# One core, a two-layer hybrid decoder: GLA mask multiplied by half blocks, and small tasks of the attention stage put in another order

**Profiler page.** How to read it: one execution, slowest core, us unless ns; L and a number is a source line. 1 busy time by engine, 2 the same in 40 slices (tenths; PEclk the granted TensorE clock), 3 DMA queues, 4 the chain that set the end, 5 groups by cost and what they waited for, 6 DMA issues and landing times.

```text
span 1264.6 us, 17596 instructions
## 1 busy us (share of the span) xinstructions
PE 1238.2 (98%) x5924; PEld 967.1 (76%) x5924; DVE 754.1 (60%) x1231; ACT 526.9 (42%) x853; POOL 216.0 (17%) x139
## 2 busy tenths in 40 slices
PE   6999999999999999999999999999999999999998
PEld 5766776688888888888886668757888888888887
DVE  5689877654554544554756888685445445444444
ACT  5574347744214223234436644486442232332331
POOL 1122340021120110210521323300201102102002
PEclk9999999999999999999999999999999999999999
DMA  6221220033222322222222112201322222232233
GB/s 227 84 67 51 79 89 1 1 100 130 96 90 97 100 99 88 99 95 100 100 83 84 59 59 84 67 1 34 100 83 100 95 90 98 100 100 100 88 98 113
DMA packets 29999, 108.34 MB, mean 86 GB/s; under 512 B 3456, under 2 KB 3456, under 8 KB 29952
## 3 DMA queue, kind: packets, MB, share of 16 engines
q1 hardware_dynamic: 28800, 102.77, 24.3%
q0 software_dynamic: 720, 3.90, 0.8%
q10 hardware_dynamic: 432, 1.07, 0.3%
HBM read 105.64 MB, written 2.10 MB: 85 GB/s over the span
## 4 chain that ended last, share of the span: by engine, by line
PE 90%; DVE 4%; ACT 3%; issue 2%; DMA 1%; DVEq 0%; POOL 0%; ACTq 0%; POOLq 0%
PE bank L850 18%; PE bank L851 18%; PE bank L849 18%; PE bank L486 6%; PE bank L488 6%; PE bank L487 6%; PE bank L507 2%; PE bank L509 2%; PE bank L508 2%; PE bank L520 2%; PE bank L732 1%; PE bank L744 1%; DVE pb L1537 1%; PE bank L759 1%; DMA x<-in_x 1%
## 5 line engine op out<-in xcount | busy, mean ns | idle before, releaser
L904 ACT ACTIVATE wh<-raw 128x1024 fp32r<-128x1024 f32 x192 | 202.6, 1055 | 379.9 <-PE bank L851 246.3
L1211 DVE TENSOR_TENSOR wl<-raw,wh 128x1024 fp32r<-128x1024 f32 x156 | 242.5, 1555 | 73.5 <-ACT wh L904 73.5
L849 PE MATMUL bank<-hh,wl 128*128 128x512 f32 x512 | 200.0, 391 | 0.0
L849 PE MATMUL bank<-xmh,wl 128*128 128x512 f32 x512 | 199.3, 389 | 0.0
L851 PE MATMUL bank<-hl,wh 128*128 128x512 f32 x512 | 199.2, 389 | 0.0
L850 PE MATMUL bank<-xmh,wh 128*128 128x512 f32 x512 | 199.2, 389 | 0.0
L851 PE MATMUL bank<-xml,wh 128*128 128x512 f32 x512 | 199.2, 389 | 0.0
L850 PE MATMUL bank<-hh,wh 128*128 128x512 f32 x512 | 199.2, 389 | 0.0
L453 POOL TENSOR_TENSOR x<-x,rsb 128x512 f32<-128x512 f32 x63 | 83.3, 1321 | 589.2 <-DVE rsb L1627 589.2
L486 PE MATMUL bank<-xgh,wl 128*128 128x512 f32 x368 | 150.5, 409 | 11.6 <-DVE xgl L1219 11.6
L1616 DVE TENSOR_TENSOR sqb<-tf 128x512 f32<-128x512 f32 x64 | 44.3, 692 | 181.7 <-ACT hh L1179 181.7
(11 more groups left out here) (196 smaller groups left out, 1627.9 us busy)
## 6 DMA issues: line engine op xcount, KB each, us to landing
raw<-in_stream SPq DMA_DIRECT2D x192, 512.0 KB, 3.3
out_y<-x SPq DMA_DIRECT2D x8, 256.0 KB, 3.6
x<-in_x ACTq DMA_DIRECT2D x2, 512.0 KB, 7.8
x<-in_x POOLq DMA_DIRECT2D x2, 512.0 KB, 9.8
con<-in_consts POOLq DMA_DIRECT2D x1, 976.5 KB, 4.9
par<-in_params POOLq DMA_DIRECT2D x1, 916.0 KB, 4.9
par<-in_params POOLq DMA_DIRECT2D x1, 896.0 KB, 6.5
par<-in_params ACTq DMA_DIRECT2D x1, 20.0 KB, 2.4
```

The costliest lines, as they stand in the source:

```text
L849: pe.matmul(B.t[s][:], wl[:, s, n_block(k)], src_h[:, k], start=(k == 0), stop=False)
L904: act.activation(wh[:, s], raw[:, s], ACT.Copy).then_inc(hi_ready.sem, 1)
L1211: vec.tensor_tensor(wl[:, s], raw[:, s], wh[:, s], ALU.subtract).then_inc(lo_ready.sem, 1)
```

**Old kernel.**

| | before |
|---|---|
| device time, median of 3 runs | 1267.81 us (1266.41 to 2514.05) |
| the profiled execution: time / span | 1267.81 us / 1264.6 us |
| busy: TensorE / VectorE / ScalarE / GpSimd | 98% / 60% / 42% / 17% |
| chain that ended last | TensorE 90%, VectorE 4%, ScalarE 3% |
| granted TensorE clock | 1.00 in all 40 slices |
| 178 to 240 us, attention stage of the first layer | 62.0 us, TensorE busy 58.58 us |
| 807 to 869 us, the same stage of the second layer | 62.0 us, TensorE busy 58.66 us |

**Task.**

```python
h = rms_norm(x, attn_norm[l])
x = x + token_mix(h, pos, w_in[l], ..., w_out[l])
h = rms_norm(x, mlp_norm[l])
x = x + squared_relu_mlp(h, w_up[l], w_down[l])
```

```python
scores = jnp.where(causal, jnp.einsum('bnhcd,bnhsd->bnhcs', q_dec, k_inv), 0.0)
o_intra = jnp.einsum('bnhcs,bnhsv->bnhcv', scores, vc)
...
state, _ = decay * state + k_end^T v        # from chunk to chunk
o = o_intra + jnp.einsum('bnhcd,bnhdv->bnhcv', q_dec, s_prev)
```

**Modification.**

1. The GLA score mask (`masked_scores`) is applied to two quadrants of each 128x128 block, one instruction each, instead of to the whole block with one instruction. The other two quadrants are set to zero once a layer by a new GpSimd memset, and the constant mask is 64 columns wide instead of 128.
2. `gs0` and `gs1` leave banks 0 and 1 and are the first two in the rotation over banks 2, 3 and 6, so all that follows in the list `TURNING` moves by two places.
3. VectorE: `mask_max(j + LEAD)` comes before `masked_scores` in a step; `chosen` moves from steps 2, 4, 5 to steps 6, 8, 10; the gates of the second pair move from steps 13, 14 to 11, 12.
4. TensorE: the statistic `aost` is issued after weighing and logits in its step; at the end two blocks of `out1` instead of three are issued ahead of the last block of `out0`.
5. ScalarE: the copies of `gv0` and `gv1` follow the splitting of unit 23 instead of preceding it.

```diff
--- before.py
+++ after.py
@@ -71,7 +71,7 @@
 C_ROT = C_BLK + P
 C_EPS = C_ROT + ROPE
 C_GM = C_EPS + 1
-C_CAUSAL = C_GM + P
+C_CAUSAL = C_GM + CHUNK
 C_SCAN = C_CAUSAL + T
 C_COS = C_SCAN + T
 N_CONST = C_COS + T
@@ -100,12 +100,11 @@
 SCORE_SLOT = {2: 1}
 OUT_SLOT = {1: 0, 6: 1}
 STAT_SLOT = {j + 2 + half: 2 * pr + half for j, pr in OUT_SLOT.items() for half in range(2)}
-CHOSEN_SLOT = {2: 1, 4: 2, 5: 3}
-GATE_SLOT = {6: 0, 7: 1, 13: 2, 14: 3}
+GATE_SLOT = {j + 5 + hp: 2 * pr + hp for j, pr in OUT_SLOT.items() for hp in range(2)}
 
 
 N_MLA = H * TB
-TURNING = [f"lg{j}" for j in range(LEAD)]
+TURNING = ["gs0", "gs1"] + [f"lg{j}" for j in range(LEAD)]
 for _j in range(N_MLA):
     TURNING += [f"lg{_j + LEAD}"] if _j + LEAD < N_MLA else []
     TURNING += [f"gs{2 * SCORE_SLOT[_j] + i}" for i in range(2)] if _j in SCORE_SLOT else []
@@ -141,7 +140,7 @@
     + [("gk0", 1), ("mkst0", 6), ("mk1", 5), ("gk1", 0), ("mkst1", 7), ("mv0", 4)]
     + [("gg0", 1), ("mv1", 5), ("gg1", 0), ("gg2", 1), ("ketr0", 2), ("ketr1", 3), ("gg3", 0)]
     + [("gv0", 4), ("gv1", 5), ("gv2", 6), ("gv3", 7)]
-    + [("gs0", 0), ("gs1", 1)] + [(name, (2, 3, 6)[i % 3]) for i, name in enumerate(TURNING)]
+    + [(name, (2, 3, 6)[i % 3]) for i, name in enumerate(TURNING)]
     + [("inc00", 4), ("inc01", 5), ("inc10", 7), ("inc11", 1)]
     + [(f"go{h}", 7 * (h % 2)) for h in range(GLA_H)]
     + [(f"pt{j}", 4 + j % 2) for j in range(N_ATT)]
@@ -319,7 +318,7 @@
         rb_ready = S("rb_ready", 2)
         last_added = ctx.enter_context(nc.semaphore("last_added"))
         ones_ready = S("ones_ready", 0)
-        zeroed = S("zeroed", 3)
+        zeroed = S("zeroed", 4)
         ik_ready = S("ik_ready", 4)
         kr_ready = S("kr_ready")
         rel_used = S("rel_used", 3 * IDX_H)
@@ -434,6 +433,10 @@
                     pool.wait_ge(*hi_ready.at(l, u + AHEAD))
                     pool.tensor_tensor(wl[:, u % 2], raw[:, u % 2], wh[:, u % 2], ALU.subtract)\
                         .then_inc(lo_ready.sem, 1)
+                    if u == 11:
+                        pool.wait_ge(*rel_used.at(l, 3 * IDX_H - 1))
+                        alone(pool)
+                        pool.memset(sct[:], 0.0).then_inc(zeroed.sem, 1)
                     if u == 19:
                         pool.wait_ge(*B.filled(l, "mv1"))
                         alone(pool)
@@ -817,15 +820,15 @@
                     if j in STAT_SLOT:
                         h = STAT_SLOT[j]
                         stat(l, f"gst{h}", ones[:], sq_of(f"gst{h}"))
-                    if j % PAIR == LAG + 3 and j > PAIR:
-                        b = j // PAIR - 1
-                        stat(l, f"aost{b}", blk, sq_of(f"aost{b}"))
                     if j in OUT_SLOT:
                         gla_out(OUT_SLOT[j])
                     if j >= LAG and (j - LAG) % 2 == 1:
                         weigh_pair(j - LAG - 1)
                     if j % 2 == 0 and N_MLA <= j + PAIR_LEAD < N_ATT:
                         logits_pair(j + PAIR_LEAD)
+                    if j % PAIR == LAG + 3 and j > PAIR:
+                        b = j // PAIR - 1
+                        stat(l, f"aost{b}", blk, sq_of(f"aost{b}"))
                     if j in FIRST_OUT:
                         first_out(0, *FIRST_OUT[j])
                 stat(l, "aost3", blk, sq_of("aost3"), cols=SOON)
@@ -833,9 +836,9 @@
                 stat(l, "aost4", blk, sq_of("aost4"), cols=LATE)
 
 
-                first_out(1, 0, 3)
+                first_out(1, 0, 2)
                 first_out(0, KB - 1, KB)
-                first_out(1, 3, KB)
+                first_out(1, 2, KB)
                 for d in range(2, KB):
                     feature_unit(l, N_IN + d, f"out{d}", xgh, xgl, order=MIXED)
 
@@ -1089,14 +1092,14 @@
                                 .then_inc(*B.on_read(f"dv{tb}"))
                         relevant(0)
                     if u == 22:
-                        act.wait_ge(*zeroed.at(l, 2))
+                        act.wait_ge(*zeroed.at(l, 3))
                         for pr in range(2):
                             act.wait_ge(*B.filled(l, f"ketr{pr}"))
                             src = B[f"ketr{pr}"][:].rearrange("p (t c) -> p t c", t=TB)
                             cols = slice(pr * P, (pr + 1) * P)
                             act.activation(ke[0:64, 0, :, cols], src[0:64], ACT.Copy)
                             act.activation(ke[64:P, 1, :, cols], src[64:P], ACT.Copy).then_inc(*B.on_read(f"ketr{pr}"))
-                    if u == 22:
+                    if u == 23:
                         for tb in range(2):
                             act.wait_ge(*B.filled(l, f"gv{tb}"))
                             act.activation(gvt[:, tb], B[f"gv{tb}"][:], ACT.Copy, scale=rcol[:, tb:tb + 1])\
@@ -1480,11 +1483,11 @@
                     if h == 2:
                         vec.wait_ge(*B.filled(l, "go1"))
                     src = B[f"gs{h}"][:, 0:TB * CHUNK].rearrange("p (t c) -> p t c", t=TB)
-                    m = con[:, C_GM:C_GM + P].rearrange("p (a c) -> p a c", a=2)
-                    vec.tensor_tensor(sct[:, h % 2].rearrange("p t (a c) -> p t a c", a=2),
-                                      src.unsqueeze(2).to_broadcast([P, TB, 2, CHUNK]),
-                                      m.unsqueeze(1).to_broadcast([P, TB, 2, CHUNK]), ALU.mult)\
-                        .then_inc(*B.on_read(f"gs{h}"))
+                    for hp in range(2):
+                        r = slice(64 * hp, 64 * hp + 64)
+                        m = con[r, C_GM:C_GM + CHUNK].unsqueeze(1).to_broadcast([64, TB, CHUNK])
+                        op = vec.tensor_tensor(sct[r, h % 2, :, r], src[r], m, ALU.mult)
+                    op.then_inc(*B.on_read(f"gs{h}"))
 
                 def mix_half(i):
                     f = use_factor(f"gst{i}")
@@ -1547,6 +1550,7 @@
                 def out_mix(b):
                     mix(4 + b, f"aost{b}", f"ao{b}", (G_MLA if b < 2 else G_DSA) + b % 2)
 
+                vec.wait_ge(*zeroed.at(l, 1))
                 masked_scores(0)
                 masked_scores(1)
                 for j in range(LEAD):
@@ -1576,15 +1580,15 @@
                 for j in range(N_ATT):
                     if j + 1 < N_ATT:
                         normalise(j + 1)
+                    if j + LEAD < N_ATT:
+                        mask_max(j + LEAD)
                     if j - 1 in SCORE_SLOT:
                         for h in range(2 * SCORE_SLOT[j - 1], 2 * SCORE_SLOT[j - 1] + 2):
                             masked_scores(h)
-                    if j + LEAD < N_ATT:
-                        mask_max(j + LEAD)
                     if j < 2:
                         states(1, j)
-                    if j in CHOSEN_SLOT:
-                        chosen(CHOSEN_SLOT[j])
+                    if j in (6, 8, 10):
+                        chosen(j // 2 - 2)
                     if j - 1 in STAT_SLOT:
                         mix_half(STAT_SLOT[j - 1])
                     if j in GATE_SLOT:
@@ -1749,7 +1753,7 @@
         c[64 + ROPE // 2 + j, C_ROT + j] = 1.0
         c[64 + j, C_ROT + ROPE // 2 + j] = 1.0
     c[:, C_EPS] = EPS
-    c[:, C_GM:C_GM + P] = ((i[:, None] % CHUNK) <= (i[None, :] % CHUNK)) & (i[:, None] // CHUNK == i[None, :] // CHUNK)
+    c[:, C_GM:C_GM + CHUNK] = (i[:, None] % CHUNK) <= np.arange(CHUNK)[None, :]
     c[:, C_CAUSAL + T - P:C_CAUSAL + T] = np.where(i[None, :] <= i[:, None], 0.0, NEG)
     c[:, C_SCAN:C_SCAN + T] = (np.arange(T) % CHUNK) != 0
     half = ROPE // 2
```

**Outcome.** Change in run time: +0.53%.

The changed kernel is slower. It took 1273.87 us (median of 6 timed executions, 1271.65 to 1274.59), the kernel before 1266.58 us beside it: 7.3 us more, a ratio of 1.0053 with a 95% interval of 1.0041 to 1.0064. The profiled execution of the changed kernel took 1271.47 us and has a span of 1269.7 us, 5.1 us more than the span of before. So about 5.1 us are in the order of the work as the trace shows it, and about 2.2 us are something that the median execution has and the profiled one has not.

A forecast was written before the change was run, and what follows sets the result against it. TensorE was taken to bound the kernel, with only its pauses moving. Per layer +0.55 + 0.7 + 0.7 - 1.0 - 0.5 = +0.45 us, for two layers about +0.9 us, gave 1268.7 us, range 1265.5 to 1271.0.

The forecast's parts named there:

- The order of masking and mask_max: Attention stage: with mask_max ahead, the gst0 statistic, already waiting 0.2 us for masked scores, waits some 0.7 us more.
- The start of the stage: Start of attention: later gv0 and gv1 copies and new bank dependence start the first transposes about 0.55 us later.
- The wait for the last mask gone by the bank rotation: Attention stage: lg15 gets bank 6 instead of 2, so the first DSA logits lose their 1.0 us wait.
- the gates moved off the crowded stretch: Attention stage: moving the gates may save 0.5 of the 0.8 us of waits for normalised probabilities.
- One block of out1 fewer ahead of the last block of out0: End of the stage: the block taken away adds its 0.7 us to the 0.27 us wait of out0's last block.
- The memset and `chosen` off the path: GpSimd memset and `chosen`: claimed to lie off the path, with no term in the sum.
- TensorE's clock: The prediction had no term for TensorE's clock; it let the change only move TensorE's pauses.

**Why the prediction was wrong.**

The main cause of the 7.3 us is the exchanged order of two VectorE tasks: mask_max of step 6 now stands ahead of the masking of the scores gs2 and gs3, so VectorE waits 0.87 us for logits and the masks come later, and with them a TensorE matmul (the gst0 statistic) that waits 1.61 us for them. With this order alone put back, the changed kernel took 1268.51 instead of 1273.87 us; made alone in the kernel before, it took it from 1266.72 to 1270.57 us. Issuing one block of out1 fewer ahead of the last block of out0 is the second cause (1.4 us of the span).

The prediction was 1268.7 us, +0.9 us on a base of 1267.81 us, by a sum of +0.45 us a layer. Measured was 1273.87 us, +7.3 us on 1266.58 us, and in the profiled execution the first layer lost 2.67 us and the second 2.46 us. Of the 2.2 us by which the sum fell short in the first layer, 1.06 us are gains that were forecast and did not come, 0.72 us are the order, and 0.46 us the start of the stage. Term by term:

- **The order of masking and mask_max, forecast +0.7 us a layer.** The direction was right and the size half of what came: gst0 fell back by another 1.42 us a layer. The forecast added only the 0.69 us of mask_max. It overlooked that VectorE does not reach mask_max of step 6 with its logits ready: it waited 0.87 us for them, a gap which the masks used to fill. With the order put back alone, the stage became 1.59 us shorter in each layer; the exchange made alone in the kernel before lengthened it by 1.23 us.
- **The start of the stage, forecast +0.55 us.** It was +1.01 us to the first transpose in the first layer, +0.79 us in the second. The forecast had the new bank dependence, which is most of it: with the old banks put back alone +0.25 us remained. But it took the half blocks for as cheap as whole ones; they took 1.74 instead of 1.28 us for two heads.
- **The wait for the last mask gone by the bank rotation, forecast -1.0 us, and the gates moved off the crowded stretch, -0.5 us.** Only 0.44 us in all came back between gst0 and the last block of out0 (0.41 us in the second layer). The wait for the last mask did vanish, but VectorE sets the pace there: the transposes then waited 0.79 us for normalised probabilities, and the logits 0.62 us for ScalarE's reading of the aost0 statistic, which the change issues later. And the gates did not leave the crowded stretch: one of them (0.75 us) now stands between the masks of steps 14 and 15, whose starts are 1.80 us apart where they were 1.14. With the old banks alone put back, the stage of a layer without a clock fall took 71.53 us, against 71.53 and 71.32 us in the two layers of the changed kernel. With the old place of the gates put back it took 0.3 and 0.5 us longer, so with the new banks the gates did help, in spite of the 0.79 us.
- **One block of out1 fewer ahead of the last block of out0, forecast +0.7 us.** Right: 0.68 us.
- **The memset and `chosen` off the path.** For the memset the traces bear it out: TensorE has no new wait for GpSimd, and the memset, 0.95 us, lies at 99.9 us, in the projections. For `chosen` they speak against it: its last instruction, 0.42 us, moved from 199.88 us to 213.39 us, into a stretch (208.5 to 222 us) in which VectorE shows no idle time and TensorE waits for it. What it costs is not shown, as it was never moved alone.
- **TensorE's clock, put at nothing in the forecast.** About 2.2 us of the 7.3 are no part of the profiled execution. Over the 12 executions the spans of the changed kernel run from 1269.7 us at a clock of 0.999 to 1272.8 us at 0.997. Only 2 of them lie within 0.5 us of the lowest; with the order put back alone it was 9 of 10, and with the order alone changed in the kernel before 4 of 9. A fall inside the stage was seen in two other kernels, the changed one with the old banks and the one with order, banks and out1 all put back. Both times it came right behind a TensorE wait of 1.89 us for the last mask, and it cost 1.6 and 1.2 us by comparison of two layers of one execution. The same wait had no fall behind it in the other layer, so a long wait makes a fall possible, not certain. In the changed kernel itself no trace caught a fall inside the stage; that its falls follow the 1.61 us wait is argued from the counts, not shown. With the gates put back, which kept this wait, 3 of 4 executions showed no excess (spans of 1270.4 to 1270.6 us at a clock of 1.00).

The Trainium skill, "TensorE: Matmul & The Clock Gate", Part 1, says that the array's clock has two levels, set by how busy the array has been recently, and that the periods in which this is judged do not start with the kernel. The 5 us at a mean granted clock of 0.66 behind the long wait, with 1.00 before and after, agree with the first. That the same wait came with and without a fall fits the second, which no run here tests by itself.

**What to carry to other kernels.**

Before two tasks of an engine are exchanged, look at what each of them has to wait for: a task whose inputs are ready belongs into the idle time ahead of one whose inputs are late, and the price of moving it behind is the duration of the other plus the whole gap (here 0.68 + 0.54 us in the kernel before, where the stage grew by 1.23 us). Where several engines take turns in setting the pace, a removed wait is worth only what the next engine leaves of it; measure from mark to mark, not by the wait in brackets. And a pause of TensorE among small matmuls may be followed by a fall of its clock, in some executions only: here a wait of 1.89 us cost another 1.2 and 1.6 us. So compare medians and spans, not one profile.

**What the runs showed of the hardware.**

- The granted clock fell for a few us behind single TensorE waits of 1.89 us, though TensorE was 97 to 98% busy over the span; one fall cost 1.2 to 1.6 us, and two layers with the same wait in one execution differed.
- A VectorE tensor_tensor from PSUM on 64 partitions by 256 elements took 0.42 us, on 128 partitions by 512 elements 0.68 us. Others of the changed kernel on 64 partitions by 512 elements, also from PSUM, took 0.68 and 0.69 us: the number of partitions gave nothing back, and halving the elements saved only 0.26 us.
